# Feed-forward up projection: the loop over token chunks moved inside the loop over weight tiles

### Which function is being tuned?

```python
D_MODEL = 1024
D_FF = 2816

def half_ffn(x, g, w_up, w_down):
    a, b = jnp.split(rmsnorm(x, g) @ w_up, 2, axis=-1)
    return x + 0.5 * ((jax.nn.silu(a) * b) @ w_down)
```

### What was edited?

In every up step but the first (n0 = 0), the loop over the three chunks becomes the innermost one, so three matmuls in a row have the same weight tile and write to three PSUM banks. The half u becomes the outermost loop. The signal that a half is done is split in two: `ug_ok` for the gate half, on which ScalarE's silu waits, and `up_ok` for the other, on which VectorE's product now waits too. Before its first matmul into a bank, TensorE waits for `gate_ok` of the same chunk of the step before (u = 0), or for `hid_ok` (u = 1).

```diff
-        up_ok, gate_ok, hid_ok = sem("up_ok"), sem("gate_ok"), sem("hid_ok")
+        ug_ok, up_ok, gate_ok, hid_ok = sem("ug_ok"), sem("up_ok"), sem("gate_ok"), sem("hid_ok")
...
-                        act.wait_ge(up_ok, q + 1)
+                        act.wait_ge(ug_ok, q + 1)
                         if q0 >= 2:
                             act.wait_ge(hid_ok, q - 1)
                         nc.scalar.activation(gate[:, q0 % 2], ps_up[:, c, 0, 0:CH], ACT.Silu).then_inc(gate_ok, 1)
...
                             dve.wait_ge(gate_ok, q + 1)
+                            dve.wait_ge(up_ok, q + 1)
                             if q0 >= 2:
                                 dve.wait_ge(hlo_ok, q - 1)
                             nc.vector.tensor_tensor(hid[:, q0 % 2], gate[:, q0 % 2], ps_up[:, c, 1, 0:CH],
...
-                    if kind == "up":
+                    if kind == "up" and n0:
+                        for u in range(2):
+                            for k in range(KT):
+                                for term, (w, x) in enumerate(((w_hi, xn_lo), (w_lo, xn_hi), (w_hi, xn_hi))):
+                                    for c in range(NCH):
+                                        q = i * (NCH * 4) + NCH * m + c
+                                        if k == 0 and term == 0:
+                                            pe.wait_ge(hid_ok if u else gate_ok, q - (NCH - 1))
+                                        last = nc.tensor.matmul(ps_up[:, c, u, 0:CH], w[:, s, u, k],
+                                                                x[:, k, c * CH:(c + 1) * CH],
+                                                                start=k == 0 and term == 0,
+                                                                stop=k == KT - 1 and term == 2)
+                                        if k == KT - 1 and term == 2:
+                                            last.then_inc(up_ok if u else ug_ok, 1)
+                    elif kind == "up":
                         for c in range(NCH):
                             q0 = NCH * m + c
...
-                            last.then_inc(up_ok, 1)
+                                last.then_inc(up_ok if u else ug_ok, 1)
```

### What did one profiled run look like?

The page is one execution under the profiler, slowest core; times in us unless marked ns, Lnnn a source line. Parts: engine busy times, 40 slices in busy tenths (PEclk is TensorE's granted clock), DMA queues, the critical chain, the costliest instruction groups (busy, mean ns, idle before and its releaser), DMA issues. The chain is left out here.

```text
span 2827.4 us, 38200 instructions
## 1 busy us (share of the span) xinstructions
PE 2693.7 (95%) x15387; PEld 2606.9 (92%) x15387; DVE 1010.9 (36%) x2038; ACT 696.8 (25%) x1254; POOL 723.7 (26%) x395
## 2 busy tenths in 40 slices
PE   7999999999998899999886898998999999999998
PEld 6999999999997599999864787998999999999998
DVE  5122222222234699960044553423222222222226
ACT  5111111111123421111153774212311111111112
POOL 5222222222214021121221311422522222222221
PEclk8999999999999899999966899999999999999999
DMA  4111111111103111223312201431111111111101
GB/s 134 40 46 45 45 45 35 41 45 45 45 1 127 40 38 45 64 79 95 86 36 51 47 1 56 141 117 47 51 46 44 31 45 45 45 45 39 36 30 75
DMA packets 193659, 153.43 MB, mean 54 GB/s; under 512 B 34477, under 2 KB 178265, under 8 KB 193261
## 3 DMA queue, kind: packets, MB, share of 16 engines
q1 hardware_dynamic: 193516, 151.37, 18.2%
HBM read 124.04 MB, written 23.34 MB: 52 GB/s over the span
## 5 line engine op out<-in xcount | busy, mean ns | idle before, releaser
L359 PE MATMUL f1ps_up<-xn_lo,f1w_hi 128*128 128x384 f32 x1056 | 354.0, 335 | 8.5 <-POOL xn_lo L314 8.5
L359 PE MATMUL f2ps_up<-xn_lo,f2w_hi 128*128 128x384 f32 x1056 | 354.0, 335 | 6.3 <-POOL xn_lo L314 6.3
L360 PE MATMUL f2ps_up<-xn_hi,f2w_lo 128*128 128x384 f32 x1056 | 353.5, 335 | 0.0
L361 PE MATMUL f2ps_up<-xn_hi,f2w_hi 128*128 128x384 f32 x1056 | 353.5, 335 | 0.0
L360 PE MATMUL f1ps_up<-xn_hi,f1w_lo 128*128 128x384 f32 x1056 | 353.4, 335 | 0.0
L361 PE MATMUL f1ps_up<-xn_hi,f1w_hi 128*128 128x384 f32 x1056 | 353.3, 335 | 0.0
L359 PE MATMUL d_ps<-xn_lo,d_w_hi 128*128 128x384 f32 x864 | 294.6, 341 | 6.5 <-POOL xn_lo L314 5.0
L360 PE MATMUL d_ps<-xn_hi,d_w_lo 128*128 128x384 f32 x864 | 293.3, 339 | 0.0
L361 PE MATMUL d_ps<-xn_hi,d_w_hi 128*128 128x384 f32 x864 | 293.2, 339 | 0.0
L517 DVE TENSOR_TENSOR f2hid<-f2gate,f2ps_up 128x384 f32<-128x384 f32 x66 | 36.6, 555 | 503.2 <-ACT f2gate L486 503.2
L517 DVE TENSOR_TENSOR f1hid<-f1gate,f1ps_up 128x384 f32<-128x384 f32 x66 | 36.6, 555 | 503.1 <-ACT f1gate L486 503.1
(11 more groups left out here) (313 smaller groups left out, 5231.9 us busy)
## 6 DMA issues: line engine op xcount, KB each, us to landing
f1raw<-in_w_ffn_up SPq DMA_DIRECT2D x44, 512.0 KB
f2raw<-in_w_ffn_up SPq DMA_DIRECT2D x44, 512.0 KB
d_raw<-in_w_in SPq DMA_DIRECT2D x35, 512.0 KB, 4.1
p_dram<-stage SPq DMA_DIRECT2D x20, 576.0 KB, 3.2
f1raw<-in_w_ffn_down SPq DMA_DIRECT2D x11, 1024.0 KB
f2raw<-in_w_ffn_down SPq DMA_DIRECT2D x11, 1024.0 KB
b_sg<-p_dram SPq DMA_DIRECT2D x16, 576.0 KB, 4.9
x_dram<-xT SPq DMA_DIRECT2D x1, 4608.0 KB, 15.2
```

What stands on the lines that cost most here:

```text
L359: nc.tensor.matmul(out, w_hi, x_lo, start=first, stop=False)
L360: nc.tensor.matmul(out, w_lo, x_hi, start=False, stop=False)
L361: return nc.tensor.matmul(out, w_hi, x_hi, start=False, stop=final)
```

### How fast was the old version?

| what | value |
|---|---|
| time, median of 3 runs (lowest to highest) | 2820.48 us (2819.18 to 2821.06) |
| profiled execution: its time / its span | 2829.2 us / 2827.4 us |
| mean granted TensorE clock | 0.961 of full speed |
| TensorE matmul (PE) busy | 2693.7 us, 95%, 15,387 instructions |
| TensorE weight load (PEld) busy | 2606.9 us, 92%, 15,387 instructions |
| VectorE (DVE) / ScalarE (ACT) / GpSimd (POOL) busy | 1010.9 / 696.8 / 723.7 us |
| first network's up matmuls (L359, L360, L361) | 3 x 1056, mean 335 ns each |
| second network's up matmuls | 3 x 1056, mean 335 ns each |

### Faster or slower?

Slower: a run takes 5.3% more time than it did.

The changed kernel takes 2969.86 us (median of 4 runs, 2968.46 to 2971.89) against 2820.77 us: a ratio of 1.0528, 95% interval 1.051 to 1.0546, or 149 us more. The prediction had 2922 us, 102 us more, with a range up to 2945 us: the right direction, two thirds of the size, outside the range.

What follows compares the result with a forecast made beforehand. The prediction took TensorE's instruction stream to bound both networks; stalls of 61 us (up to up) and 43 us (up to down) made 104 us, taken as 102 us for slight ScalarE overlap: 2922 us, range 2890 to 2945 us.

Steps and rivals of the forecast that it cites:

- The bound: Both feed-forward networks: TensorE's instruction stream bounds them, never idle from 200 to 400 us, one matmul each 173 ns.
- No gain from the repeated tile: Reordered up steps: a load for each matmul and the same 173 ns, since six matmuls showed six loads.
- The chain and the stalls: Up-step ends: one chunk's turn 1.64 us; stalls 2.8 us 11 times and 2.1 us 10 times per network, 104 us.
- The step that failed: Both networks: TensorE sets the end, so the stalls sum to 104 us, taken as 102 us: 2922 us.
- The rival: Up steps: repeated loads dropped or cheapened, 6,048 matmuls each 17 ns sooner, about 2,819 us; faster 0.06, same 0.03.

### Why was the prediction wrong in size?

The main cause of the 149 us: with the three chunks innermost, all three finish at once at the end of an up step, their product, copy and silu run one chunk after the other on two buffers, and TensorE waits for that chain: 99 us of standing still at 42 boundaries, and 46 us more because the granted clock fell behind 26 of them. With the new matmul order kept, but three buffers for the gate and the product and the silus taken ahead of the copies, the kernel took 2823 us, a ratio of 0.9998 to the kernel before (0.9985 to 1.0012): the loss is gone whole.

1. *The bound.* It was said that TensorE's stream, 173 ns a matmul, sets the time in both networks. That was right: from first to last matmul the two networks took 1652.4 us before and 1797.1 us after, and these 144.7 us are nearly all of the 149.
2. *No gain from the repeated tile.* It was said that each matmul still loads its weights, since two matmuls on one tile in the kernel before showed two loads. Right: 15,387 loads for 15,387 matmuls before and after, and three matmuls on one tile take 0.52 us, 173 ns each. The line of the profile behind that, six loads and six matmuls where the norm spreads its scale over the partitions (L353), was weaker than it was taken for: the program issues three matmuls there and the trace holds six, so two records belong to one matmul, and that line alone doesn't show that a repeated tile is loaded again. The Trainium skill, "TensorE: Matmul & The Clock Gate", section "Back-to-back issue gap", says that in a stream of weight loads and matmuls both set the spacing; the traces are consistent with that, as neither the loads nor the spacing changed when the tile repeated.
3. *The chain and the stalls.* One chunk's turn, from a product through copy and silu to the next product, was put at 1.64 us and measured 1.61 and 1.52 us. The stall was put at 2.8 us in 22 places and 2.1 us in 20, 104 us, taken as 102 us; it measured 2.6 to 2.8 us and 1.95 us, 99 us. This part was right.
4. *The step that failed.* The sum took the stalls as the whole cost, and so every matmul behind a stall at 173 ns. It gave the clock behind a stall no term, without a reason. The trace shows otherwise: behind 26 of the 42 stalls the granted clock is near half for some 3 us, the lower of the two levels, 1.2 GHz. After 1.8 us of standing still, 12 matmuls took 3.75 us at a clock of 0.54, and the next 24 took 3.96 us at 1.00. That is the missing 46 us: 99 and 46 make 145 of the 149 us. It is shown, not only argued: with the stalls kept about as long but filled with useless matmuls, the clock stayed at 1.00 and the kernel took 2927 us, 43 us less than the changed kernel and 5 us above the forecast, which had only the stalls. The Trainium skill, "TensorE: Matmul & The Clock Gate", section "A second HAM failure mode: psum-queue depth-cycling", tells of another kernel, with bf16 matmuls of 512 columns, in which frequent short idle times between groups of matmuls, while PSUM banks are cycled, make the clock swing between its two levels, so that the throughput falls although the median matmul runs at the full clock. This case's trace agrees: a clock of 0.54 behind a wait of 1.8 us for PSUM to be emptied.
5. *The rival.* That the repeated load might give 17 ns back for each of 6,048 matmuls fell with point 2: without the stalls the new order ran no faster than the old one, 2823 us.

With the signals split in two but the matmul order of before, the kernel took 2822 us (ratio 0.9995, 0.9977 to 1.0014): that part of the change shows no cost.

What stays open: why 16 of the 42 stalls, of the same length as the others, were not followed by the lower clock; whether the third buffer would be enough without the silus taken ahead; and where the last 4 us of the 149 are.

### What carries over to other kernels?

A loop order that makes several results end together moves their elementwise work from under the matmuls to the boundary behind them; count the chain of one result and the buffers that let the next one start, before counting what the order saves. Where TensorE was never idle, a stall of a few microseconds can cost more than its length: here 99 us of stalls became 145 us, by the granted clock behind them. Look for repeated weight loads in the trace before reckoning on reuse: here each matmul loaded its tile, repeated or not.

### What did the runs show of the hardware?

Stalls of 2 to 3 us, in which TensorE's longest single idle time was 1.2 us (twice) or 1.8 us, were followed, in 26 cases of 42, by a granted clock of about half instead of 1.00 for some 3 us (once some 6). Doing 550 matmuls for nothing made the kernel 43 us faster than leaving TensorE idle for about the same time (2927.25 against 2969.86 us). A weight tile that the next two matmuls used again was loaded each time: 15,387 loads for 15,387 matmuls, with no time gained (2823.15 us without the stalls, against 2821.28 us for the old order).
